# A mixer's sine arguments made in its front by ScalarE and GpSimd, with cosines from the fraction's absolute value

## The diff under test

All 16 angle arrays of a layer are made in the front, in four parts of 4, 4, 3 and 5 steps, in tiles that are idle then: `v`, `hn` and a new `late` for the products, `qk` for the rounded values. ScalarE makes one product per direction (no quarter turn) and rounds a whole part at once; GpSimd takes off the rounding constant and subtracts. Parts 3 and 4 reuse the places in `qk` of parts 1 and 2, so their rounding waits for GpSimd. In the steps ScalarE takes the absolute value of the fraction, two sines of the fraction, and the cosine as a sine with a bias of a quarter turn. `fracs` leaves VectorE. Two operations of VectorE on two elements per row, a `tensor_scalar` each in `score` and `sums`, become `tensor_tensor` with the factor from memory.

```diff
+TURN_STEPS = (4, 4, 3, 5)
...
-        phase = sb("phase", [P, 2, SEQ])
-        turns = sb("turns", [P, 2, 2, SEQ])
+        late = sb("late", [P, 5, SEQ])
...
+        turn_parts = (v[:].rearrange("p t n -> p (t n)"), hn[:, 0], hn[:, 1, 0:3 * SEQ],
+                      late[:].rearrange("p i t -> p (i t)"))
+        whole_parts = [qk[:].rearrange("p a h t -> p (a h t)")[:, at:at + n * SEQ] for at, n in ((0, 4), (4 * SEQ, 4), (0, 3), (3 * SEQ, 5))]
...
+        def turn_part(i):
+            return next(b for b in range(len(TURN_STEPS)) if i < sum(TURN_STEPS[:b + 1]))
+        def turns_of(i):
+            b = turn_part(i)
+            at = (i - sum(TURN_STEPS[:b])) * SEQ
+            return turn_parts[b][:, at:at + SEQ]
...
             for l in range(DEPTH):                                    # GpSimd
+                for b in range(len(TURN_STEPS)):
+                    pool.wait_ge(s["phase_ready"], len(TURN_STEPS) * l + b + 1)
+                    nc.gpsimd.tensor_scalar(whole_parts[b], whole_parts[b], ROUND, None, ALU.subtract).then_inc(s["whole_ready"], 1)
+                    pool.wait_ge(s["whole_ready"], len(TURN_STEPS) * l + b + 1)
+                    nc.gpsimd.tensor_tensor(turn_parts[b], whole_parts[b], turn_parts[b],
+                                            ALU.subtract).then_inc(s["frac_ready"], 1)
                 for i in range(GP):
...
-            def phases(l, i):
+            def phases(l, b):
+                if b == 0:
+                    act.wait_ge(s["small_dve"], 2 * l + 2)
+                first = sum(TURN_STEPS[:b])
+                for i in range(first, first + TURN_STEPS[b]):
+                    for d in range(2):
+                        ins = nc.scalar.activation(turns_of(i)[:, d * NCH:(d + 1) * NCH], cst[:, C_T:C_T + NCH], ACT.Copy,
+                                                   scale=small[:, 4, 2 * i + d:2 * i + d + 1])
...
+            def nearest(l, b):
+                act.wait_ge(s["act_chain"], phases_done[b])
+                if b >= 2:
+                    act.wait_ge(s["frac_ready"], len(TURN_STEPS) * l + b - 1)
+                nc.scalar.activation(whole_parts[b], turn_parts[b], ACT.Copy, bias=ROUND).then_inc(s["phase_ready"], 1)
+            def trigs(l, i):
                 n = GP * l + i
-                nc.scalar.activation(phase[:, 0, c], cst[:, C_T:C_T + NCH], ACT.Copy, scale=turn)
-                ins = nc.scalar.activation(phase[:, 1, c], cst[:, C_T:C_T + NCH], ACT.Identity, bias=col[:, 17:18], scale=turn)
...
+                act.wait_ge(s["frac_ready"], len(TURN_STEPS) * l + turn_part(i) + 1)
                 if n >= 3:
                     act.wait_ge(s["products"], n - 2)
-                nc.scalar.activation(trig[:, n % 3, 0], turns[:, i % 2, 1], ACT.Sin, scale=-TWOPI)
...
+                nc.scalar.activation(trig[:, n % 3, 0], turns_of(i), ACT.Abs).then_inc(s["act_chain"], 1)
+                nc.scalar.activation(trig[:, n % 3, 1], turns_of(i), ACT.Sin, scale=-TWOPI)
+                nc.scalar.activation(trig[:, n % 3, 2], turns_of(i), ACT.Sin, scale=TWOPI)
+                act.wait_ge(s["act_chain"], chain[0])
+                nc.scalar.activation(trig[:, n % 3, 0], trig[:, n % 3, 0], ACT.Sin, bias=col[:, 16:17],
+                                     scale=-TWOPI).then_inc(s["trig_ready"], 1)
...
                 phases(l, 0)                                          # ScalarE, front
+                phases(l, 1)
                 nearest(l, 0)
                 for k in range(2):
+                    if k:
+                        phases(l, 2)
+                        nearest(l, 1)
+                        phases(l, 3)
                     u = unit(l, "zu", k)
                     full(u)
                     nc.scalar.activation(uT[:, 2 * k:2 * k + 2, :], ...)
+                nearest(l, 2)
+                nearest(l, 3)
                 for k in range(PAIRS):
                     u = unit(l, "bt", k)
                     full(u)
                     nc.scalar.activation(bw[:, k], ...)
-                phases(l, 1)
-                trigs(l, 0, lambda: nearest(l, 1))
+                trigs(l, 0)
                 for i in range(STEPS):
-                    if i + 2 < GP:
-                        phases(l, i + 2)
-                        trigs(l, i + 1, lambda: nearest(l, i + 2))
-                    elif i + 1 < GP:
+                    if i + 1 < GP:
                         trigs(l, i + 1)
+                    if i == 1:
+                        act.wait_ge(s["frac_ready"], len(TURN_STEPS) * (l + 1))
...
-            def fracs(l, i):
-                n = GP * l + i
-                dve.wait_ge(s["phase_ready"], n + 1)
-                stt(turns[:, i % 2], turns[:, i % 2], ROUND, phase[:], ALU.subtract,
-                        ALU.subtract).then_inc(s["frac_ready"], 1)
...
-                ts(col[:, c:c + 2], least, SLOPES[h], None, ALU.mult).then_inc(s["score_ready"], 1)
+                tt(col[:, c:c + 2], least, col[:, 24 + 2 * h:26 + 2 * h], ALU.mult).then_inc(s["score_ready"], 1)
...
-                ts(col[:, 82 + c:84 + c], col[:, 82 + c:84 + c], col[:, 14:15], None, ALU.mult).then_inc(s["sums_ready"], 1)
+                tt(col[:, 82 + c:84 + c], col[:, 82 + c:84 + c], col[:, 14:15].to_broadcast([P, 2]),
+                   ALU.mult).then_inc(s["sums_ready"], 1)
```

More of the change, by code:

```diff
@@ L367, in encoder @@
         names = """in_x0 in_x1 in_cst in_par in_b in_c in_glu in_wr out_done unit_done emptied_act emptied_dve act_chain
-            dve_chain sumsq rstd hn_ready small_act small_dve cw_ready phase_ready frac_ready trig_ready bu_ready
+            dve_chain sumsq rstd hn_ready small_act small_dve cw_ready phase_ready frac_ready whole_ready trig_ready bu_ready
             bu_read bu_turned ri_ready scanned summed c_done gin gtanh g_ready gss_done gss_root qs_ready
@@ L718, in norm_empty @@
                     ins.then_inc(s["emptied_act"], 1)
-            def phases(l, i):
-                n = GP * l + i
[L723 to L728, removed]
-                    nc.scalar.activation(phase[:, 0, c], cst[:, C_T:C_T + NCH], ACT.Copy, scale=turn)
[L730 to L741, removed]
-                n = GP * l + i
-                act.wait_ge(s["frac_ready"], n + 1)
+            phases_done = {}
+            def phases(l, b):
[6 more added lines that the diff above has]
+                                                   scale=small[:, 4, 2 * i + d:2 * i + d + 1])
+                chain[0] += 1
+                phases_done[b] = chain[0]
+                ins.then_inc(s["act_chain"], 1)
@@ L762, in attention @@
                         full(unit(l, f"turn{h - 2}"))
+                    else:
+                        act.wait_ge(s["trig_ready"], GP * l + sum(TURN_STEPS[:h + 2]))
                     for m in range(2):
@@ L894, in _ @@
                         else:
+                            act.wait_ge(s["trig_ready"], GP * l + TURN_STEPS[0])
                             nc.scalar.activation(v[:, k - 4], pb, ACT.Copy).then_inc(s["emptied_act"], 1)
@@ L1117, in _ @@
             link(nc.vector.memset(col[:, 17:18], 0.25))
+            link(nc.vector.memset(col[:, 16:17], 0.5 * math.pi))
+            for h in range(HEADS):
+                link(nc.vector.memset(col[:, 24 + 2 * h:26 + 2 * h], SLOPES[h]))
             link(nc.vector.memset(col[:, 18:19], EPS))
@@ L1417, in _ @@
                     dve.wait_ge(s["in_cst"], 16)
-                fracs(l, 0)
-                fracs(l, 1)
                 stack = Stack(None)
@@ L1435, in _ @@
                         scan(l, i)
-                    if i + 2 < GP:
-                        fracs(l, i + 2)
                     if i == LOCAL_AT + 1:
```

## What the kernel has to compute

```python
def ssm_direction(u_c, lam_re, lam_im, log_step, b_re, b_im, c_re, c_im, reverse):
    lam = lax.complex(lam_re.astype(f32), lam_im.astype(f32))
    step = jnp.exp(log_step.astype(f32))[:, None]
    lam_bar = jnp.exp(lam * step)
    b_bar = ((lam_bar - 1.0) / lam)[:, :, None] * b
    bu = jnp.einsum('blgh,gph->blgp', u_c, b_bar)
    a = jnp.broadcast_to(lam_bar, (1, bu.shape[1]) + lam_bar.shape)
    _, states = lax.associative_scan(_scan_combine, (a, bu), reverse=reverse, axis=1)
    return jnp.real(jnp.einsum('blgp,ghp->blgh', states, c))

# one layer
q, k, v, u = columns of rmsnorm(x) @ w_in
y_ssm = ssm_mixer(u, ...)             # both directions, gelu, gate, norm
y_att = diff_attention(q, k, v, ...)  # softmax(s1) - lam * softmax(s2), per head
x = x + concat(y_ssm, y_att) @ w_out
x = x + swiglu or moe_swiglu(rmsnorm(x))
```

## Where the time went without the edit

| what | before |
|---|---|
| median of 3 runs | 1440.24 us |
| span of the profiled execution | 1437.0 us |
| TensorE busy | 1348.0 us (94%) |
| VectorE busy | 875.8 us (61%) |
| ScalarE busy | 694.7 us (48%) |
| GpSimd busy | 135.4 us (9%) |
| chain that ended last | PE 73%, DMA 9%, DVE 9%, ACT 5% |

### Its profile

The page is one execution under the profiler, slowest core; times in us unless marked ns, Lnnn a source line. Parts: engine busy times, 40 slices in busy tenths (PEclk is TensorE's granted clock), DMA queues, the critical chain, the costliest instruction groups (busy, mean ns, idle before and its releaser), DMA issues.

```text
span 1437.0 us, 19125 instructions
## 1 busy us (share of the span) xinstructions
PE 1348.0 (94%) x7246; PEld 980.9 (68%) x7246; DVE 875.8 (61%) x1138; ACT 694.7 (48%) x1023; POOL 135.4 (9%) x111
## 2 busy tenths in 40 slices
PE   6996889999899779899999999999999999999996
PEld 6865558888787555776766667676766666666663
DVE  6888754454398875666565665555665555665552
ACT  4568443434246863445454544454444444444442
POOL 0455200000006640000000000000000000000000
PEclk9997999999899889899999999999999999999999
DMA  8541325443643126699999999999999999999993
GB/s 347 173 171 34 126 106 215 177 175 124 265 125 117 63 66 236 258 411 390 410 421 421 421 421 419 410 421 422 420 422 421 408 420 421 421 421 420 421 421 164
DMA packets 66329, 435.58 MB, mean 303 GB/s; under 512 B 8192, under 2 KB 14720, under 8 KB 16576
## 3 DMA queue, kind: packets, MB, share of 16 engines
q1 hardware_dynamic: 64848, 429.60, 74.4%
q0 software_dynamic: 1392, 4.78, 1.0%
HBM read 429.11 MB, written 2.10 MB: 300 GB/s over the span
## 4 chain that ended last, share of the span: by engine, by line
PE 73%; DMA 9%; DVE 9%; ACT 5%; SPq 2%; issue 2%; ACTq 0%; DVEq 0%
PE ps L2208 19%; PE ps L2243 11%; PE ps L2194 9%; PE ps L2096 7%; PE ps L1863 6%; PE ps L2225 6%; PE ps L2075 4%; DMA raw<-wmoe 4%; DMA first_ring<-wmoe 4%; PE ps L2001 2%; PE ps L1978 2%; SPq L548 2%; DVE raw L1321 1%; PE ps L1901 1%; PE ps L1989 1%
## 5 line engine op out<-in xcount | busy, mean ns | idle before, releaser
L2096 PE MATMUL ps<-wsplit,xh 128*128 128x512 f32 (+1 forms) x352 | 111.4, 388 | 5.0 <-DVE hv L1388 3.4
L1398 DVE TENSOR_TENSOR low_raw<-raw,last_uppers 128x2048 fp32r<-128x2048 f32 x39 | 89.2, 2289 | 38.5 <-ACT last_uppers L839 38.5
L1398 DVE TENSOR_TENSOR low_first<-first_ring,first_uppers 128x2048 fp32r<-128x2048 f32 x31 | 70.8, 2291 | 37.8 <-ACT first_uppers L839 37.8
L2243 PE MATMUL ps<-raw,hn 128*64 128x256 f32 x784 | 92.4, 382 | 0.0
L1863 PE MATMUL ps<-hT,mixw 128*128 128x256 f32 x384 | 89.4, 394 | 3.1 <-DMA mixw<-wmix 2.2
L1398 DVE TENSOR_TENSOR low_raw<-raw,first_uppers 128x2048 fp32r<-128x2048 f32 x31 | 70.8, 2289 | 32.6 <-ACT first_uppers L839 32.6
L1668 DVE TENSOR_TENSOR hv<-hv,ps 128x256 f32<-128x256 f32 x56 | 23.6, 421 | 105.3 <-ACT hv L989 105.3
L1362 DVE TENSOR_TENSOR wsplit<-raw,wsplit 128x2048 fp32r<-128x2048 f32 x33 | 74.5, 2289 | 20.1 <-ACT wsplit L798 20.1
L1863 PEld LDWEIGHTS ps<-hT,mixw 128*128 128x128 f32 x384 | 75.0, 198 | 15.2 <-issue 2.5
L2243 PE MATMUL ps<-last_ring,hn 128*64 128x256 f32 x704 | 83.2, 382 | 0.0
L989 ACT ACTIVATE hv<-ps 128x256 f32<-128x256 f32 x56 | 21.5, 384 | 127.5 <-PE ps L2208 127.5
(11 more groups left out here) (352 smaller groups left out, 3013.0 us busy)
## 6 DMA issues: line engine op xcount, KB each, us to landing
raw<-wmoe SPq DMA_DIRECT2D x148, 1024.0 KB, 22.4
first_ring<-wmoe SPq DMA_DIRECT2D x95, 1024.0 KB, 23.4
last_ring<-wmoe SPq DMA_DIRECT2D x91, 1024.0 KB, 23.2
raw<-wdense SPq DMA_DIRECT2D x33, 1024.0 KB, 5.0
mixw<-wmix SPq DMA_DIRECT2D x12, 2048.0 KB, 8.3
cyt<-bmat SPq DMA_DIRECT2D x2, 2048.0 KB, 12.1
cw<-cmat SPq DMA_DIRECT2D x2, 2048.0 KB, 18.4
qk<-wglu SPq DMA_DIRECT2D x2, 1024.0 KB, 5.0
```

Source lines behind the costliest of these rows:

```text
L1398: tt(lows[at], ring[at], uppers[k % UPPERS].bitcast(F32), ALU.subtract).then_inc(s["lo_done"], 1)
L2096: ins = mm(to, x2[:, fx, t * P:(t + 1) * P], of, start=(fx == 0 and i == 0), stop=(fx == KT - 1 and i == 2))
L2243: ins = mm(to, xlight[:, m % 2, fx], of[:, :, q * P:(q + 1) * P], start=(fx == 0), stop=(fx == KT - 1), tile_position=(0, LCAP * q))
```

## Expected

Late steps were taken as bound by a VectorE-ScalarE loop, earlier ones by TensorE's projections; some 10 us won per layer, less about 3 us in the front, net 13 to 14 in all, gave 1427 us (1417 to 1437).

## Timing with the edit

New time over old: 1.0169, so slower.

| what | before | after |
|---|---|---|
| median | 1439.26 us (4 runs) | 1464.87 us (4 runs) |
| all runs | 1437.15 to 1445.99 | 1456.85, 1459.89, 1469.84, 1472.01 |
| span of the profiled execution | 1437.0 us | 1458.1 us (its own time 1459.89) |
| VectorE busy | 875.8 us | 871.7 us |
| ScalarE busy | 694.7 us | 674.3 us |

The change made the kernel slower: the ratio of after to before is 1.0169, with a 95% interval of 1.0121 to 1.0218. The times after fall in two groups some 12 us apart; the second trace of the changed kernel, further down, says why.

The account below looks back on a forecast made before the run.

Parts of the forecast that it names:

- what the front gives back: Front: ScalarE's last rounding waits for GpSimd, copies of b start about 2.5 us late; about 3 us in layer 0.
- the fraction: Late steps: one fraction on VectorE, 0.7 to 0.9 us, leaves the loop per pair of steps.
- The strongest way to the other side: Front: slower GpSimd subtraction, copies 6 to 8 us late per layer, about 1448 us; chance of slower 0.06.
- the one-input subtraction: Front, GpSimd: estimated at half the two-input operation's 2.7 us per 1024 elements, making 4 us per part.
- the sum: Both layers: some 10 us won in late steps less the front's loss, net 7 us per layer, 13 to 14 in all.
- The late steps: Mixer's late steps: VectorE-ScalarE loop shortens by 2 us for each of five pairs, some 10 us per layer.
- the two-element product: Late steps, VectorE: two-element multiplications at 0.65 us each were to fall to an estimated 0.15.
- the gain passes to the end: After the mixers: both feed-forward parts just start earlier, so net 7 us per layer, 13 to 14 in all, remains.

## Review

### Why the prediction was wrong

The main cause of the measured outcome: GpSimd's fractions and VectorE's six operations on the matrix C, which have both inputs in SBUF, shut each other out in the front. By the execution of 1459.89 us the six operations took 23.1 and 23.2 us in the two layers instead of 13.6, TensorE's first local outputs, 64 multiplications that need C, started 9.5 and 13.2 us late (layer 1 against its own start), and where TensorE had to wait for VectorE they ran at a granted clock of 0.50. With the same GpSimd work added to the kernel before on an idle tile, read by nobody, it took 1488.46 us instead of 1441.22; with the fractions of the changed kernel moved to VectorE it took 1432.07 us, while the changed kernel has a median of 1464.87 us. Beside this ran a second delay: ScalarE's copies of b came late, as a rounding ahead of them now waited for GpSimd. That taking it away alone does not win back the loss is shown, what it would have cost alone is not.

- **The step that failed: what the front gives back.** The prediction counted 2.5 to 3 us per layer, as a wait of ScalarE's rounding for GpSimd's first two parts, with each engine running at its own speed: 4 us of GpSimd per part, and nothing for VectorE. GpSimd's first two parts took 13.4 us in layer 0 and 13.3 in layer 1 instead of 8, so the copies of b, which stand behind that rounding, came 9.1 and 7.9 us late. In layer 0 of the execution of 1459.89 us this foreseen wait was the one that held TensorE, mis-sized by a factor of three. VectorE's stretched work on C, which the prediction did not have, ended at almost the same time: TensorE came free at 53.4 us and the work on C was done at 52.9, so mending either alone could win about half a microsecond there. In layer 1 the chain of waits goes through VectorE's operations on C and not through the rounding (start us, us, what):

```profile
420.30 4.35 DVE raw L1282
...
436.22 4.97 DVE cw L1286
441.24 13.92 PE ps L1923 x64
```

  These six operations end 19.1 us later than before the change (441.18 against 422.05): 5.9 us had come from layer 0, 3.6 from the operations on B ahead of them, which were stretched as well, and 9.6 from the six themselves.
- **A sign of it stood in the trace of the kernel before.** VectorE's fraction, with both inputs in SBUF, took 0.69 us in the front while GpSimd was idle, and in the late steps, beside GpSimd, as much as 1.49 us (chain of waits, layer 0):

```profile
132.90 1.49 DVE turns L1274
```

  The prediction took the fraction as 0.7 to 0.9 us and did not ask why it varied. VectorE's rotations, which take one input from PSUM, stood at 0.68 us with GpSimd idle or busy, before and after; a price read beside them could not be carried to a place where VectorE works from SBUF alone.
- **The strongest way to the other side was only half of what came.** It was a slower GpSimd that delays the copies of b by 6 to 8 us per layer, with 1448 us. That delay came, at 9.1 and 7.9 us. GpSimd was slower than assumed: the one-input subtraction of 1024 elements took 2.8 to 3.2 us where VectorE held it least, no less than the two-input one at 2.5 to 2.8, and not half of it. But with the copies put ahead of the late roundings the kernel still took 1471.3 us, as TensorE then stood for VectorE, 11.5 us in layer 0. The price of 1448 us had neither that wait nor the clock in it.
- **The clock was not in the sum.** In layer 1 the local outputs started after a pause of TensorE of 4.87 us and ran at a granted clock of 0.50: 13.9 us instead of 7.4, and the projection behind them 9.4 instead of 7.2. The delay grows by 9.7 us from the start of the one to the end of the other; in layer 0 the same happens in some executions and not in others, which parts the times of the changed kernel into 1457 to 1460 and 1470 to 1472 us.
- **The late steps were right in mechanism and somewhat oversized.** The forecast was 2 us for each of five pairs of steps, 10 us per layer. The pair that the prediction had read fell from 14.7 to 12.6 us, but it was the longest of layer 0: its four last pairs gave 0.2, 2.1, 2.1 and 1.1 us. From the first output's copy to the last step's reciprocal layer 0 went from 67.0 to 60.0 us and layer 1 from 67.5 to 59.6. One mis-sized term is the two-element product, taken at 0.15 us as a `tensor_tensor` and measured at 0.46 us in the mean: it still has both inputs in SBUF, and took 0.17 us while GpSimd was idle and 0.67 beside GpSimd's products.
- **That the gain passes to the end was right.** With the fractions on VectorE the late steps were 7.1 and 7.9 us shorter, the local outputs started 1.2 us later in layer 0 and 2.2 in layer 1 (against its own start), and the kernel was 9.2 us faster than the one before.

As sums, by the same execution of 1459.89 us: layer 0 ended 5.9 us later than before (9.5 us at the local outputs, 7.0 back in the late steps, and 3.4 behind them, of which 2.1 in eight multiplications that took 5.8 instead of 3.7 us; the rest was not followed up), and from there to the router layer 1 added 16.7 us; 22.6 us stood at the router, 21.1 at the end.

### What to carry to other kernels

Before work is moved to GpSimd, look at what VectorE does in the same microseconds: if its operations read both inputs from SBUF, the two can shut each other out, and up to both durations have to be added on whichever is on the path; here 13.6 us of VectorE became 23. A price for GpSimd read where VectorE works from PSUM says nothing on that. And a pause of TensorE is to be priced with the slower clock that may follow it, not with its length alone: a wait of 4.87 us was followed by 9.7 us of further delay.

### What the runs showed of the hardware

- Blocking shows as a longer instruction, not as idle time: VectorE was busy for 9.96 of the 10 us from 430 to 440 us in the changed kernel, at less than half its rate. Only the comparison with the same instruction's 2.29 us shows it.
- A pause of 4.5 us for VectorE was followed by the halved clock in layer 0, where TensorE had already stood for some 5 us shortly before. The granted clock fell from 1.00 to 0.50, and the same 64 multiplications took 1.9 times as long. After the earlier stand it was back at 1.00 by 44 us; after the second it stayed at 0.50 through the 64 multiplications and into the projection, until about 76 us, with TensorE busy for 13.00 of the 13 us from 57 to 70.
- What VectorE loses beside GpSimd's one-input subtraction does not go with its size: its operation of 2.29 us took 2.79 beside 768 elements, 3.12 beside 1024 and 4.96 to 5.08 beside 1280. Why is not known.
- GpSimd's one-input operation was no cheaper per element than its two-input one (2.77 us for 1024 elements against 2.52, the shortest records of each in the changed kernel).
